# Attention outputs: the add of two halves moves from VectorE to GpSimd, ahead of the gate's product

**Trace summary.** One profiled execution on the slowest core, in us unless ns is written; L12 is line 12 of the kernel. 1 busy time (PEld: TensorE's weight loads), 2 busy tenths in 40 slices (PEclk: granted clock), 3 DMA queues, 4 the chain that ended last, 5 costly groups with the idle time before them and its releaser, 6 DMA issues. The chain is left out here.

```text
span 1287.7 us, 19421 instructions
## 1 busy us (share of the span) xinstructions
PE 1236.3 (96%) x7039; PEld 1030.9 (80%) x7039; DVE 710.4 (55%) x1969; ACT 563.8 (44%) x1158; POOL 185.3 (14%) x193
## 2 busy tenths in 40 slices
PE   4899999999999999999979999999999998999997
PEld 1899988888888888888857778777777876888884
DVE  1856433235554212100059989799899999344444
ACT  3756321212211211211148788787888878111111
POOL 1433201010010010010000051022113106100000
PEclk8899999999999999999969999999999999999998
DMA  9855444113022444331177949848876975766662
GB/s 364 324 179 184 143 139 133 54 47 101 34 68 100 135 136 146 122 107 62 51 201 91 151 86 160 114 102 148 120 124 123 123 187 155 214 196 196 196 196 66
DMA packets 163861, 179.53 MB, mean 139 GB/s; under 512 B 35373, under 2 KB 125041, under 8 KB 159998
## 3 DMA queue, kind: packets, MB, share of 16 engines
q1 hardware_dynamic: 158502, 160.42, 50.4%
q10 hardware_dynamic: 5264, 17.86, 4.2%
HBM read 111.55 MB, written 66.69 MB: 138 GB/s over the span
## 5 line engine op out<-in xcount | busy, mean ns | idle before, releaser
L606 PE MATMUL prj_acc<-prj_hhi,til_whi 128*128 128x512 f32 (+1 forms) x800 | 285.7, 357 | 0.0
L608 PE MATMUL prj_acc<-prj_hlo,til_whi 128*128 128x512 f32 (+1 forms) x800 | 283.7, 355 | 0.0
L607 PE MATMUL prj_acc<-prj_hhi,til_wlo 128*128 128x512 f32 (+1 forms) x800 | 283.5, 354 | 0.0
L1595 DVE TENSOR_SCALAR_CACHE_REDUCE att_wts<-att_sps 128x512 f32<-128x512 f32 (+4 forms) x328 | 186.2, 596 | 100.7 <-PE att_sps L1482 98.7
L1605 DVE TENSOR_TENSOR att_wlo<-att_tps,att_whi 128x512 fp32r<-128x512 f32 (+1 forms) x336 | 183.3, 584 | 24.8 <-ACT att_whi L1558 24.1
L1558 ACT ACTIVATE att_whi<-att_tps 128x512 fp32r<-128x512 f32 (+1 forms) x336 | 160.8, 516 | 57.5 <-PE att_ops L1510 26.5
L1552 ACT ACTIVATE att_wts<-att_wts,att_nm 128x1024 f32<-128x1024 f32 (+8 forms) x200 | 175.2, 880 | 21.1 <-DVE att_nm L1600 19.6
L1495 PE MATMUL att_tps<-keep_ident,att_wts 128*128 128x128 f32 x1088 | 158.9, 277 | 10.3 <-DVE att_wlo L1605 8.2
L608 PEld LDWEIGHTS prj_acc<-prj_hlo,til_whi 128*128 128x128 f32 x800 | 150.3, 188 | 21.2
L606 PEld LDWEIGHTS prj_acc<-prj_hhi,til_whi 128*128 128x128 f32 x800 | 150.4, 188 | 20.8
L607 PEld LDWEIGHTS prj_acc<-prj_hhi,til_wlo 128*128 128x128 f32 x800 | 150.4, 188 | 20.7
(11 more groups left out here) (181 smaller groups left out, 1744.6 us busy)
## 6 DMA issues: line engine op xcount, KB each, us to landing
til_wraw<-in_w_in SPq DMA_DIRECT2D x20, 512.0 KB, 4.3
scratch_v<-val_vs SPq DMA_DIRECT2D x17, 512.0 KB, 4.3
val_xt<-in_x_prompt ACTq DMA_DIRECT2D x16, 512.0 KB, 4.4
ini_al<-in_w_ada SPq DMA_DIRECT2D x8, 1024.0 KB, 16.0
zin_zh<-scratch_z SPq DMA_DIRECT2D x16, 512.0 KB, 4.4
zin_zl<-scratch_z SPq DMA_DIRECT2D x16, 512.0 KB, 5.8
zin_xr<-in_x_prompt SPq DMA_DIRECT2D x16, 512.0 KB, 5.5
out_y_prompt<-zin_o ACTq DMA_DIRECT2D x16, 512.0 KB, 2.8
```

Of the source, the lines that this page charges most:

```text
L606: pe.matmul(out, w[0][:, k, :], hhi[:, k, cs], start=(k == 0), stop=False)
L607: pe.matmul(out, w[1][:, k, :], hhi[:, k, cs], start=False, stop=False)
L608: mm = pe.matmul(out, w[0][:, k, :], hlo[:, k, cs], start=False, stop=(k == KT - 1))
L1595: dve.tensor_scalar(weights(st, x.row, x.w0, x.n), sps[x.i % S_RING][0:x.m, 0:x.n], 1.0, None, ALU.mult, ALU.max, accum_out=top[0:x.m, e, ...
```

**Timings so far.**

| what | value |
| --- | --- |
| time, median of 3 runs | 1289.27 us (1288.6 to 1291.72) |
| the profiled execution's own time | 1289.4 us |
| its span | 1287.7 us |
| TensorE busy | 1236.3 us (96%) |
| VectorE busy | 710.4 us (55%) |
| ScalarE busy | 563.8 us (44%) |
| GpSimd busy | 185.3 us (14%) |
| GpSimd waiting for the loaded sums | 415.5 us |

**Task.**

```python
s = jnp.einsum('bqhd,bkhd->bhqk', qi, k) * sc
s = s + (Fi[:, :, :, None] - Ft[:, :, None, :])
s = jnp.where(kpos[None, :] <= qpos[:, None], s, -jnp.inf)
pr = jax.nn.softmax(s, axis=-1)
attn = jnp.einsum('bhqk,bkhd->bqhd', pr.astype(v.dtype), v)
...
z = jnp.concatenate([attn * jax.nn.silu(ag), pool * jax.nn.silu(pg)], axis=-1)
return x + gate[:, None, :] * (z @ w_out)
```

**Change tried.** ScalarE makes both copies of an output: the low half to `tmp`, the other half to `att`. GpSimd adds the two in SBUF. The add waits for all gates that GpSimd has been given before it. In an odd head, GpSimd's product of gate factor and loaded sums, which came before the wait for the output, now comes after the add. A PSUM bank is free after ScalarE's copies (`o_free`), `tmp` after GpSimd's add (`out_ok`). The list scheduler counts two copies for an output and no add on VectorE.

```diff
-    PRIORITY = {... "DVE": ("low", "add", "score", "den", "w_low")}
+    PRIORITY = {... "DVE": ("low", "score", "den", "w_low")}
...
                     if x.first and x.out.i >= O_RING:
-                        pe.wait_ge(out_ok, x.out.i - O_RING + 1)
+                        pe.wait_ge(o_free, 2 * (x.out.i - O_RING + 1))
...
                     if x.i >= O_RING:
                         act.wait_ge(out_ok, x.i - O_RING + 1)
-                    act.activation(tmp[main, b, 0:x.width], ops[b][low, 0:x.width], ACT.Copy).then_inc(low_out, 1)
+                    act.activation(tmp[main, b, 0:x.width], ops[b][low, 0:x.width], ACT.Copy).then_inc(o_free, 1)
+                    if st.pair >= 1:
+                        act.wait_ge(g_lo, gates(x) - NS + 1)
+                    act.activation(att[main, x.cols], ops[b][main, 0:x.width], ACT.Copy).then_inc(o_free, 1)
...
-                elif kind == "add":
-                    b = x.i % O_RING
-                    main, _ = halves(e)
-                    dve.wait_ge(low_out, x.i + 1)
-                    if st.pair >= 1:
-                        dve.wait_ge(g_lo, gates(x) - NS + 1)
-                    dve.tensor_tensor(att[main, x.cols], ops[b][main, 0:x.width], tmp[main, b, 0:x.width],
-                                      ALU.add).then_inc(out_ok, 1)
...
         def _(pool):
+            def add(out):
+
+                main, _ = halves(out.step.e)
+                done = NS * (out.step.pair if out.step.e == 0 else 0) + (gates(out) if out.step.e == 1 else 0)
+                if done >= 1:
+                    pool.wait_ge(g_lo, done)
+                if out.i >= 1:
+                    pool.wait_ge(out_ok, out.i)
+                pool.wait_ge(o_free, 2 * (out.i + 1))
+                pool.tensor_tensor(att[main, out.cols], att[main, out.cols], tmp[main, out.i % O_RING, 0:out.width],
+                                   ALU.add).then_inc(out_ok, 1)
+
             for out in OUTS:
                 if out.step.e == 0:
+                    add(out)
                     continue
...
+                add(out)
+                pool.wait_ge(out_ok, out.i + 1)
                 pool.wait_ge(rb_in[n % 2], 48 * (n // 2 + 1))
                 pool.tensor_tensor(a, a, r, ALU.mult).then_inc(g_mul, 1)
-                pool.wait_ge(out_ok, out.i + 1)
                 pool.wait_ge(g_mul, n + 1)
```

More of the change, by code:

```diff
@@ L1149 @@
 class Plan:
-    PRIORITY = {"PE": ("turn", "score", "value"), "ACT": ("out", "high", "exp", "w_high"), "DVE": ("low", "add", "score", "den", "w_low")}
+    PRIORITY = {"PE": ("turn", "score", "value"), "ACT": ("out", "high", "exp", "w_high"), "DVE": ("low", "score", "den", "w_low")}
     def __init__(self):
@@ L1158, in __init__ @@
         self.short = False
-        self.tables = {"turn": UNITS, "value": UNITS, "high": UNITS, "low": UNITS, "out": OUTS, "add": OUTS, "exp": PIECES, "den": STEPS,
+        self.tables = {"turn": UNITS, "value": UNITS, "high": UNITS, "low": UNITS, "out": OUTS, "exp": PIECES, "den": STEPS,
                        "w_high": W_OUT, "w_low": W_OUT}
@@ L1172, in ready @@
         if kind == "value":
-            return max(at("low", x.i), at("add", x.out.i - O_RING) if x.first else 0, self.arrived(x, x.c))
+            return max(at("low", x.i), at("out", x.out.i - O_RING) if x.first else 0, self.arrived(x, x.c))
         if kind == "score" and engine == "PE":
@@ L1182, in ready @@
         if kind == "out":
-            return max(at("value", x.last_unit.i), at("add", x.i - O_RING))
+            return at("value", x.last_unit.i)
         if kind == "low":
             return at("high", x.i)
-        if kind == "add":
-            return at("out", x.i)
         if kind == "w_high":
@@ L1200, in cost @@
             return 24 + 6 * x.n // 7 + mask + (80 if self.short else 0), 200
-        if kind in ("high", "out"):
-            return 75 + 83 * (x.n if kind == "high" else x.width) // 100, 170
+        if kind == "high":
+            return 75 + 83 * x.n // 100, 170
+        if kind == "out":
+            return 2 * (75 + 83 * x.width // 100), 170
         if kind == "exp":
@@ L1208, in cost @@
             return 300, 130
-        return (165 if kind == "score" and x.last else 65) + 207 * (x.width if kind == "add" else x.n) // 200, 130
+        return (165 if kind == "score" and x.last else 65) + 207 * x.n // 200, 130
     def run(self):
@@ L1289, in stage_finish @@
         v_in = [s.sem(f"v_in{e}") for e in range(2)]
-        names = ("s_full", "s_free", "row_ok", "exp_ok", "t_full", "hi_ok", "lo_ok", "val_ok", "low_out", "out_ok",
+        names = ("s_full", "s_free", "row_ok", "exp_ok", "t_full", "hi_ok", "lo_ok", "val_ok", "o_free", "out_ok",
                  "den_sum", "rec_ok", "g_mul", "g_hi", "g_z", "g_lo")
-        (s_full, s_free, row_ok, exp_ok, t_full, hi_ok, lo_ok, val_ok, low_out, out_ok,
+        (s_full, s_free, row_ok, exp_ok, t_full, hi_ok, lo_ok, val_ok, o_free, out_ok,
          den_sum, rec_ok, g_mul, g_hi, g_z, g_lo) = (s.sem(n) for n in names)
@@ L1660, in _ @@
         def _(pool):
+            def add(out):
[8 more added lines that the diff above has]
+                                   ALU.add).then_inc(out_ok, 1)
             for out in OUTS:
                 if out.step.e == 0:
+                    add(out)
                     continue
-                pair, cols = out.step.pair, out.cols
+                cols = out.cols
                 n = gates(out)
```

**Forecast.** TensorE, busy 356.05 of 360 us in the attention stage, was taken to set the pace, VectorE close behind. 1289.3 + 14 (ScalarE's waits after buffers) - 4 (VectorE's relief) gave about 1299 us, range 1287 to 1311.

**After the run.** New time over old: 1.0235, so slower.

The changed kernel takes 1317.88 us (median of 4 runs, 1314.13 to 1328.81) against 1290.49 for the kernel before beside it: a ratio of 1.0235, 95% interval 1.0203 to 1.0268. It is slower by 27.4 us. The profiled execution took 1319.55 us, with a span of 1317.8 us.

What follows compares the result with a forecast made beforehand.

Steps and rivals of the forecast that it cites:

- 22 us in all: Attention stage, changes of pair: ScalarE stands 22 us waiting for GpSimd's first add of the next head, behind the gate.
- some 5, 7.5 and 9.7 us: Attention stage: ScalarE's predicted standing time at the first, second and third change of pair.
- the 8 us taken off for the buffers: Attention stage: three rings of buffers let TensorE run on 2 to 3 us per wait, leaving 14 of 22 us.
- The 4 us from VectorE's relief: Attention stage: some 23 us of adds leave VectorE, but only about 4 us is gained, TensorE being 98.9% busy.
- The prediction's rival: Attention stage: VectorE is the real limit, its 23 us return, stops mostly absorbed, some 1280 us; faster was given 0.16.

**Why the prediction was wrong.**

**Main cause of the measured outcome.** The kernel became 27.4 us slower because GpSimd, which works in order, holds the gate of an odd head's last output (a wait for the loaded sums, then four operations, 5.3 us from the first to the add behind them) ahead of the next head's first add. ScalarE's copy of that head's third output needs the buffer that this add frees, and stands: 11.62, 6.77 and 3.21 us at the three changes of pair, 21.6 us in all, in which VectorE and TensorE come to a stop too. With three buffers instead of two for ScalarE's copies of the low halves, and nothing else altered, the kernel took 1291.47 us against 1290.30 before (ratio 1.0011, 0.9991 to 1.0032); with two buffers but the gate put behind the next head's first two adds it took 1294.62 against 1293.37 (1.0017, 0.9985 to 1.005). Either way the loss is gone.

**The wait was foreseen; that its sum on ScalarE came out is luck.** The prediction had GpSimd's gate stand ahead of the next head's first add and ScalarE wait for that add, 22 us in all; that is the mechanism, and 21.6 us were measured. Its split was off: some 5, 7.5 and 9.7 us against 11.62, 6.77 and 3.21, with errors that cancel. It added up start times of the kernel before, but the copy now comes 11.0 us after a head's first one (784.18 to 795.18) instead of 13.3 (781.10 to 794.38), and the sums land at other times. At the second and third change they had landed about when ScalarE came, or before: 917.37 against 917.29, 1031.23 against 1034.77. There the wait was for the gate's own operations and the add.

**The step that failed: the 8 us taken off for the buffers.** The prediction let TensorE run on for 2 to 3 us at each wait and so made 14 us out of 22. TensorE did run on for 2.4 us after ScalarE stopped at the longest wait, but it started again 2.3 us after ScalarE did, and so stood 11.58 us for ScalarE's 11.62; at the other two it stood 6.74 and 3.17 us for 6.77 and 3.21. The buffers delayed each stop and did not shorten it. My reading is that TensorE, busy 356.05 of 360 us before, had next to no time in which to make up for a stop; no run with deeper rings between the engines was made. The measured cost of the wait is 26.4 us (1317.88 with two buffers less 1291.47 with three), not 14.

**What was missing: TensorE's clock after the stop.** The three heads at whose start ScalarE waits lasted 188.57 us with the wait and 160.09 with three buffers, 28.5 us for 21.6 us of waiting in the profiled executions. After the three stops TensorE worked for 5.93, 4.67 and 3.40 us at a granted clock of 0.50, 1.2 GHz, without a pause; over the three heads the clock was 0.90, 0.95 and 0.97 where the kernel with three buffers has 1.00. At the full clock the work of these 14.0 us would have taken about half, so the slow clock cost some 7 us by this estimate, which is the size of the 6.9 us over the waiting. No run takes the clock's part away by itself. The Trainium skill, "TensorE: Matmul & The Clock Gate", Part 1, says that the array drops to half its clock once it has been idle; the trace agrees, with 0.50 after 11.58 us without a matmul and after the two shorter stops.

**The 4 us from VectorE's relief did not come.** The prediction counted a gain of 4 us, the time TensorE was idle in 360, and put no price on the added copies of 592 ns: ScalarE, busy 294.88 of 360 us, seemed to have room. With the wait taken away the kernel is as fast as before, not 4 us faster: the interval of 0.9991 to 1.0032 reaches no further than a gain of 1.2 us. A second copy on ScalarE alone, in the kernel before, cost 11.1 us (1301.38 against 1290.30); some of that may come from VectorE's add, which waits for the copy there. With three buffers, VectorE's adds gone and the engines' orders of before, the loss is 8.4 us; the orders of the change bring it to 1.2. Between 11.1 and 8.4 lie 2.7 us, with intervals that overlap (1.0052 to 1.0114 and 1.0041 to 1.0087) and a wait that only the first of the two runs has, so what VectorE gave back isn't measured. Why the copies cost so much is argued, not shown: ScalarE's copies of the weights stand behind them in its list, and the value products wait for those.

**The other side.** The prediction's rival was that VectorE is the true limit and some 1280 us would come out. The kernel with three buffers speaks against it: no wait of ScalarE for GpSimd, VectorE's adds gone, and 1291.47 us, with TensorE busy 353.78 of the 360 us from 700 to 1060 us and VectorE 313.63.

So the prediction's +22, less 8, less 4 stands against 26.4 us for the wait with the slow clock behind it, and a loss of 1.2 us, not clear of noise, where the gain should be. As steps between measured kernels, which add up by themselves, from 1290.3 us: 8.4 for the copies with the adds off VectorE, less 7.3 for the orders that the scheduler makes of that, and 26.4 for the wait: 1317.8.

**What to carry to other kernels.**

When work moves to an engine that works in order, look at what stands ahead of it in that engine's list, above all at waits for loads: the engine's free time (GpSimd was busy 65 of 360 us) says nothing of when it is free. A third buffer, or a list in which the short work that others wait for goes ahead of the long wait, brought the time back to that of the kernel before. And where TensorE is nearly always busy (356.05 of 360 us here), count a stop of an engine that feeds it in full, add the slow clock that followed each stop here, and take nothing off for buffers unless a trace shows that they shorten the stop. Price an added instruction even on an engine that looks free: ScalarE was idle for 65 of 360 us, and the kernel with a second copy there took 11.1 us longer.

**What the runs showed of the hardware.**

- Half the partitions cost as much as all in these shapes. ScalarE's copy of 64 x 512 from PSUM took 592 ns, that of 128 x 512 (line 1558) 594 ns; GpSimd's add of 64 x 512 took 1281 ns in the stretch up to 1085 us, its product of 128 x 512 there 1286 ns. So the two copies of an output cost as much as two copies of all 128 partitions.
- GpSimd's add took 1281 ns against 685 ns on VectorE, 1.87 times as long (VectorE read one operand from PSUM). The Trainium skill, "GPSIMD Engine Reference", section 3.1, gives 1.96 for a longer add; the trace is near it. The Trainium skill, "GPSIMD Engine Reference", section 1, says that GpSimd shares its SBUF interfaces with VectorE and that VectorE's instructions with two SBUF inputs can contend; here VectorE's subtraction of 128 x 512, which reads one operand from PSUM, took 683 ns with GpSimd's adds beside it and 682 ns without, so no run here shows it.
